# Attention steps taken in pairs, and the last feed-forward products in another order

### Which function is being tuned?

```python
# block 2, per layer: projections, then three attention branches
s = (einsum('bqhd,bkhd->bhqk', qn, k_nope) + einsum('bqhr,bkr->bhqk', qr, k_rope)) * scale
y_a = softmax(s) @ v                       # branch a: 8 heads, 256 keys
y_b = dilated_mixer(q_b, k_b, v_b)         # branch b: 3 groups of 4 heads, banded masks
s = einsum('bchd,bcnhd->bhcn', q_row, kg) * scale + bias
y_c = softmax(s) @ vg                      # branch c: 8 heads, bias from rpb
merged = g0 * (y_a @ w_pa) + g1 * (y_b @ w_pb) + g2 * (y_c @ w_pc)
x = x + merged @ w_o
h = rms_norm(x)                            # every layer of both blocks ends so
x = x + (silu(h @ w1) * (h @ w3)) @ w2     # 2816 wide
```

### What was edited?

`TURNS` groups the 24 steps: 2 and 3, 4 and 5, 6 and 7 of branch a and 16 and 17, 18 and 19 of branch c form pairs, every other step stays alone. TensorE does the scores, transposes and weighted products of a pair in one group, after the piece of the pair's last step; maxima, exponentials and scalings cover four heads. The low part of piece 14 is made ahead of the scaling, where it was made after it. In the last unit of the feed-forward the activation is transposed, rounded and subtracted by k tile of 128 into two PSUM banks, and the down products come in another order, with the next layer's first transposes between them.

```diff
+TURNS = [(0,), (1,), (2, 3), (4, 5), (6, 7)] + [(m,) for m in range(8, 16)] + \
+    [(16, 17), (18, 19), (20,), (21,), (22,), (23,)]
+TURN_ENDING = {steps[-1]: u for u, steps in enumerate(TURNS)}
...
+                def last_act_t(i):
+                    pe.wait_ge(*a_ready.by(L, i + 1))
+                    for kk, full in enumerate((end_t, at_full)):
+                        for t in range(NT):
+                            mm = nc.tensor.transpose(bank(TR + kk)[:, t * P:(t + 1) * P],
+                                                     mlp_act[:, t, kk * P:(kk + 1) * P], ident[:, :])
+                        mm.then_inc(full.sem, 1)
...
                     for t in range(NT):
                         down_bank((ah, al), 0, slot, 0, t, False, False)
-                    act_t(i)
-                    for t in range(NT):
-                        mm = down_bank((ah, al), 0, slot, 1, t, False, False)
-                    mm.then_inc(piece_used.sem, 1)
+                    last_act_t(i)
+                    down_bank((ah, al), 0, slot, 1, 0, False, False)
                     pe.wait_ge(*split_ready.by(L, q + 2))
-                    pe.wait_ge(*al_ready.by(L, i + 1))
-                    for n, t in ((0, 0), (0, 1), (1, 0)):
-                        down_bank((xh, xl), 6, end_slot, n, t, False, True).then_inc(acc_full.sem, 1)
+                    down_bank((xh, xl), 6, end_slot, 0, 0, False, True,
+                              (end_low.by(L, 1), al_ready.by(L, i + 1))).then_inc(acc_full.sem, 1)
+                    down_bank((xh, xl), 6, end_slot, 0, 1, False, True).then_inc(acc_full.sem, 1)
+                    down_bank((ah, al), 0, slot, 1, 1, False, False).then_inc(piece_used.sem, 1)
                     if after is not None:
                         norm1(after, (0, 1))
+                    down_bank((xh, xl), 6, end_slot, 1, 0, False, True).then_inc(acc_full.sem, 1)
                     down_bank((xh, xl), 6, end_slot, 1, 1, False, True).then_inc(piece_used.sem, 1)
...
-                    if m < STEPS - 1:
-                        attend(m)
+                    if m < STEPS - 1 and m in TURN_ENDING:
+                        attend(TURN_ENDING[m])
...
-                        scores(m + 1)
+                        scores(TURN_ENDING[m] + 1)
...
+                def last_act_high():
+                    act.wait_ge(*end_t.by(L, 1))
+                    nc.scalar.activation(xh[:, 6, :], bank(TR)[:, 0:SEQ], ACT.Copy).then_inc(end_high.sem, 1)
+                    act.wait_ge(*at_full.by(L, FFI))
+                    nc.scalar.activation(xh[:, 7, :], bank(TR + 1)[:, 0:SEQ], ACT.Copy).then_inc(ah_ready.sem, 1)
...
-                    if m + 1 < STEPS:
-                        softmax_exp(m + 1)
-                    if m == 17:
+                    if m + 1 < STEPS and m in TURN_ENDING:
+                        softmax_exp(TURN_ENDING[m] + 1)
+                    if m == 18:
...
+                def last_act_low():
+                    v.wait_ge(*end_high.by(L, 1))
+                    nc.vector.tensor_tensor(xl[:, 6, :], bank(TR)[:, 0:SEQ], xh[:, 6, :].bitcast(F32),
+                                            ALU.subtract).then_inc(end_low.sem, 1)
+                    v.wait_ge(*ah_ready.by(L, FFI))
+                    nc.vector.tensor_tensor(xl[:, 7, :], bank(TR + 1)[:, 0:SEQ], xh[:, 7, :].bitcast(F32),
+                                            ALU.subtract).then_inc(al_ready.sem, 1)
...
-                    if m < STEPS - 1:
+                    if m == STEPS - 1:
+                        break
+                    if u is not None:
                         probs_out()
-                    if m >= 1 and (m - 1) % 4 == 3 and m != 20:
-                        output((m - 1) // 4)
-                    if m + 1 < STEPS:
-                        row_max(m + 1)
...
+                        row_max(u + 1)
...
-                        elif m not in (1, 22):
-                            split_low(L, q + 2)
-                        unit_sums(m + 1)
-                        if m in (1, 22):
-                            split_low(L, 14 if m == 1 else 35)
...
+                    elif m != 22:
+                        split_low(L, q + 2)
+                    if u is not None:
+                        unit_sums(u + 1)
+                    if m == 22:
+                        split_low(L, 35)
```

More of the change, by code:

```diff
@@ L165, in block2_transposes @@
     for m in range(STEPS):
-        order.append((("pt", m), 2 if 8 <= m < 16 else 1))
+        if m in TURN_ENDING:
+            u = TURN_ENDING[m]
+            order.append((("pt", u), 2 if 8 <= m < 16 else len(TURNS[u])))
         order += {5: [("cq", 2)], 7: [("ck", 2)]}.get(m, [])
@@ L211, in build @@
         one_exp = sb("one_exp", [P, 1])
-        smax = sb("smax", [P, 4])
+        smax = sb("smax", [P, 8])
         den = sb("den", [P, 40])
@@ L263, in build @@
         cv = part(arena, 11776, NT, 512)
-        prob = part(arena, 12800, 768)
-        prob_t = part(arena, 13568, 768)
-        biased = part(arena, 14336, 768)
+        prob = part(arena, 12800, 1024)
+        prob_t = part(arena, 13824, 768)
+        biased = part(arena, 14592, 768)
+        biased_c = part(arena, 3072, 1024)
         fin = part(arena, 0, NT, D)
@@ L288, in build @@
         a_ready, at_full, ah_ready, al_ready = S["a_ready"], S["at_full"], S["ah_ready"], S["al_ready"]
+        end_t, end_high, end_low = S["end_t"], S["end_high"], S["end_low"]
         aq_ready, ak_ready = S["aq_ready"], S["ak_ready"]
@@ L368, in transposed, with heads_of_turn @@
             kind, _, j = step_kind(m)
-            return xf[:, :, :].rearrange("p a b -> p (a b)") if kind == "b" and j % 2 else prob_t
+            if kind == "b":
+                return xf[:, :, :].rearrange("p a b -> p (a b)") if j % 2 else prob_t
+            return xf[:, TURNS[TURN_ENDING.get(m, TURN_ENDING.get(m + 1))].index(m), :]
+        def heads_of_turn(u):
+            return [(step, hh) for step in TURNS[u] for hh in range(2)]
         def group_order(j):
@@ L532, in act_t, with down_bank @@
                     mm.then_inc(at_full.sem, 1)
-                def down_bank(left, k0, slot, n, t, start, stop):
+                def last_act_t(i):
[5 more added lines that the diff above has]
+                        mm.then_inc(full.sem, 1)
+                def down_bank(left, k0, slot, n, t, start, stop, ready=(None, None)):
                     for kk in range(2):
+                        if ready[kk] is not None:
+                            pe.wait_ge(*ready[kk])
                         mm = split_product(bank(ACC + 2 * n + t), *left, k0 + kk, t,
@@ L795, in _, with scores @@
                 transpose_k(L, TR2["bk_rest"] + 1, lambda t, k: stage[1][:, t, k * P:(k + 1) * P], (2, 3))
-                def scores(m):
-                    kind, t, j = step_kind(m)
-                    tq = slice(t * P, (t + 1) * P)
+                def scores(u):
+                    kind = step_kind(TURNS[u][0])[0]
                     if kind == "a":
[L802 to L806, removed]
+                        for i, (step, hh) in enumerate(heads_of_turn(u)):
+                            _, t, j = step_kind(step)
+                            mm = nc.tensor.matmul(bank(ACC + i // 2)[:, (i % 2) * SEQ:(i % 2 + 1) * SEQ],
+                                                  aq_t[0:A_QK, 2 * j + hh, t * P:(t + 1) * P],
+                                                  ak_t[0:A_QK, 2 * j + hh, :], start=True, stop=True)
                     elif kind == "c":
-                        for hh in range(2):
+                        for i, (step, hh) in enumerate(heads_of_turn(u)):
+                            _, t, j = step_kind(step)
                             rows = slice(64 * hh, 64 * hh + 64)
-                            mm = nc.tensor.matmul(bank(ACC + hh)[:, 0:SEQ],
-                                                  c_t[rows, j, tq], c_t[rows, 4 + j, :],
+                            mm = nc.tensor.matmul(bank(ACC + hh)[:, (i // 2) * SEQ:(i // 2 + 1) * SEQ],
+                                                  c_t[rows, j, t * P:(t + 1) * P], c_t[rows, 4 + j, :],
                                                   start=True, stop=True)
                     else:
+                        _, t, j = step_kind(TURNS[u][0])
+                        tq = slice(t * P, (t + 1) * P)
                         for place in (0, 2, 1):
@@ L824, in scores, with probs_t @@
                     mm.then_inc(s_full.sem, 1)
[L826 to L829, removed]
+                def probs_t(u):
+                    n = TR2["pt", u]
+                    pe.wait_ge(*unit_ready.by(L, u + 1))
+                    blocks = 6 if step_kind(TURNS[u][0])[0] == "b" else 4 * len(TURNS[u])
                     for b0 in range(0, blocks, 4):
@@ L832, in probs_t, with weighted @@
                                                     for b in range(b0, min(b0 + 4, blocks))])
-                def weighted(m):
```

(171 more changed lines are left out.)

13 lines of the change are left out of this document (7 added, 6 removed).

### What does the profiler show before the change?

How to read it: one execution, slowest core, us unless ns; L and a number is a source line. 1 busy time by engine, 2 the same in 40 slices (tenths; PEclk the granted TensorE clock), 3 DMA queues, 4 the chain that set the end, 5 groups by cost and what they waited for, 6 DMA issues and landing times.

```text
span 1567.4 us, 18687 instructions
## 1 busy us (share of the span) xinstructions
PE 1551.3 (99%) x7646; PEld 1271.1 (81%) x7646; DVE 1061.4 (68%) x1402; ACT 770.0 (49%) x900; POOL 40.1 (3%) x28
## 2 busy tenths in 40 slices
PE   8999999999999999999999999999999999999998
PEld 6888888888888888887777888888887777888886
DVE  5778556576875656976667876656866667776555
ACT  5646444356454444664345454444664345464443
POOL 0100000001000000000020100000000020100000
PEclk9999999999999999999999999999999999999999
DMA  8525555454355554434543555554534643555551
GB/s 308 201 97 211 188 188 189 168 185 157 112 210 188 188 188 151 168 134 162 139 147 131 190 189 189 185 190 148 172 136 156 153 144 124 208 204 189 181 192 58
DMA packets 54965, 267.24 MB, mean 171 GB/s; under 512 B 18784, under 2 KB 19936, under 8 KB 25056
## 3 DMA queue, kind: packets, MB, share of 16 engines
q1 hardware_dynamic: 41504, 262.02, 46.9%
q10 hardware_dynamic: 13376, 4.02, 1.8%
HBM read 264.98 MB, written 1.05 MB: 170 GB/s over the span
## 4 chain that ended last, share of the span: by engine, by line
PE 96%; DVE 2%; DMA 1%; ACT 0%; issue 0%; SPq 0%; DVEq 0%
PE psum L438 28%; PE psum L440 28%; PE psum L439 28%; PE psum L476 4%; PE psum L530 1%; PE psum L861 1%; PE psum L822 1%; PE psum L804 1%; PE psum L852 1%; PE psum L810 1%; DMA raw<-in_weights 1%; PE psum L660 0%; PE psum L644 0%; DVE xf L1355 0%; DVE xl L1361 0%
## 5 line engine op out<-in xcount | busy, mean ns | idle before, releaser
L1332 DVE TENSOR_TENSOR wl<-raw,wh 128x2048 fp32r<-128x2048 f32 (+1 forms) x247 | 555.0, 2250 | 270.8 <-ACT wh L944 267.7
L944 ACT ACTIVATE wh<-raw 128x2048 fp32r<-128x2048 f32 (+2 forms) x249 | 465.3, 1873 | 397.6 <-PE psum L440 390.2
L438 PE MATMUL psum<-wh,xh 128*128 128x512 f32 (+1 forms) x1632 | 646.1, 396 | 5.1 <-DVE xl L1361 3.3
L440 PE MATMUL psum<-wh,xl 128*128 128x512 f32 (+1 forms) x1632 | 632.2, 387 | 0.0
L439 PE MATMUL psum<-wl,xh 128*128 128x512 f32 (+1 forms) x1632 | 631.2, 387 | 0.0
L438 PEld LDWEIGHTS psum<-wh,xh 128*128 128x128 f32 x1632 | 306.6, 188 | 75.9 <-issue 15.0
L440 PEld LDWEIGHTS psum<-wh,xl 128*128 128x128 f32 x1632 | 306.5, 188 | 63.0
L439 PEld LDWEIGHTS psum<-wl,xh 128*128 128x128 f32 x1632 | 307.0, 188 | 57.4
L438 PE MATMUL psum<-wh,ah 128*128 128x512 f32 (+1 forms) x360 | 140.4, 390 | 0.0
L440 PE MATMUL psum<-wh,al 128*128 128x512 f32 (+1 forms) x360 | 139.3, 387 | 0.0
L439 PE MATMUL psum<-wl,ah 128*128 128x512 f32 (+1 forms) x360 | 139.3, 387 | 0.0
(11 more groups left out here) (176 smaller groups left out, 1085.5 us busy)
## 6 DMA issues: line engine op xcount, KB each, us to landing
raw<-in_weights SPq DMA_DIRECT2D x233, 1024.0 KB, 4.8
raw<-in_weights SPq DMA_DIRECT2D x10, 512.0 KB, 3.5
raw<-in_weights SPq DMA_DIRECT2D x4, 832.0 KB, 4.3
raw<-in_weights SPq DMA_DIRECT2D x12, 256.0 KB, 8.2
arena<-in_rpb ACTq DMA_DIRECT2D x32, 96.0 KB, 8.5
raw<-in_weights SPq DMA_DIRECT2D x2, 768.0 KB, 4.8
out<-arena SPq DMA_DIRECT2D x3, 256.0 KB, 3.1
x<-in_x SPq DMA_DIRECT2D x4, 128.0 KB, 3.3
```

The lines of the kernel that those rows point to most:

```text
L438: nc.tensor.matmul(dst, lh, right(wh, slot), start=start, stop=False)
L440: return nc.tensor.matmul(dst, ll, right(wh, slot), start=False, stop=stop)
L944: nc.scalar.activation(wh[:, slot, 0:n], raw[:, slot, 0:n], ACT.Copy).then_inc(high_ready.sem, 1)
L1332: nc.vector.tensor_tensor(wl[:, slot, 0:n], raw[:, slot, 0:n], wh[:, slot, 0:n].bitcast(F32), ALU.subtract).then_inc(split_ready.sem, 1)
```

### What were the times without the change?

| | before |
|---|---|
| measured, median of 3 | 1568.73 us |
| profiled execution, its own time | 1569.11 us |
| span of the profile | 1567.4 us |
| PE busy | 1551.3 us (99%) |
| DVE busy | 1061.4 us (68%) |
| ACT busy | 770.0 us (49%) |
| chain that ended last | PE 96%, DVE 2%, DMA 1% |
| granted TensorE clock, mean | 0.999 of full speed |

### What did the forecast say?

The prediction took TensorE to bound the kernel throughout. It summed 1568.7 - 3.7 (merged groups) - 2.0 (layer-end waits) + 2.2 (new wait for step 3's piece) = 1565.2 us, and predicted 1565.0 us, range 1561.0 to 1568.2.

### Faster or slower?

Run time stayed within half a per cent, down by 0.39%.

The changed kernel took 1562.80 us (median of 5 runs, 1561.83 to 1563.23) against 1568.59 us before in the same comparison: ratio 0.9961, 95% interval 0.9949 to 0.9972. It is 5.8 us faster. The spans of the two profiled executions differ by 6.0 us (1567.4 and 1561.4 us), so the traces can be read against each other.

A forecast was written before the change was run, and what follows sets the result against it.

The forecast's parts named there:

- TensorE bounds, and only its waits and drains pay: Whole kernel: TensorE is busy 99% of the span, so only what it stops waiting for or draining between streams pays.
- The next layer's first transposes, one bank of products (1.36 us) earlier, take the waits at the boundaries away: End of each feed-forward unit: earlier transposes and activation by halves remove most of 3.3 us of low-part waits; 2 us gained.
- Ten merged groups of small products: Attention, five groups per layer: gaps at three edges saved, somewhat more in branch c; 0.3 to 0.5 us each, about 3.7 together.
- A wait of 1.5 us ahead of weight piece 14: After the scores of steps 2 and 3: 4.4 us to the low part against 2.9 us of narrow piece; 2.2 us lost.
- Other pairs have two pieces' time for their softmax and hide it: Pairs other than steps 2 and 3: they have 11 us for their softmax and should hide it.
- The way to 1573 us: Most pairs: exponentials and scalings end over 0.8 us late, TensorE waits ten times; about 1573 us; slower by over 0.3% given 0.05.

### Why was the prediction right, and which of its terms were mis-sized?

**The outcome.** Forecast were 1565.0 us, within 1561.0 to 1568.2; measured were 1562.8 us, 2.2 us below the forecast and within the range. The higher chance (0.60) had been put on a change within 0.3%; the measured one is 0.39%, to which 0.35 was given. The main cause of the gain is the new end of the feed-forward: alone it made the kernel 3.2 us faster (1565.7 for 1568.9 us), over half of the whole. The pairs of attention steps alone gave 2.8 us (1566.1 us), and the two add up. "In the starts" means below: by the start of the same large product of TensorE, compared between two traces.

**TensorE bounds, and only its waits and drains pay: right.** TensorE does the same 7646 instructions before and after at 99% busy, and the whole difference of the spans, 6.0 us, is found again in the starts. The granted clock is 0.999 of full speed in both profiles.

**The next layer's first transposes, one bank of products (1.36 us) earlier, take the waits at the boundaries away: right, but put at 2.0 us where it is 3.45 us in the starts.** This is the term of the sum that was furthest off among the gains. I took a share of the 3.3 us that the profile gives for TensorE's seven waits for low parts. Five of the seven do lie at the boundaries (0.52, 0.52, 0.33, 0.51, 0.33, so 2.2 us), but each of them costs more in the starts than the profile counts as idle: 0.77 to 0.79 us for 0.52, and 0.56 us for 0.33. 0.16 us of that is the overlap with the last pass ahead of the wait, and the rest is the late successor of the product that waited. Five such make 3.45 us. The second wait of a boundary went with the first, since DVE's whole chain starts earlier. Splitting the last activation by k tile was rightly put down as what lets it arrive in time: with the activation transposed and split whole, the boundaries kept their gain, but each of the four last units of the feed-forward lost 0.36 to 0.39 us, 1.5 us in all.

**Ten merged groups of small products at 0.3 to 0.5 us, with a gap at each of three edges, 3.7 us in all: the mechanism right, the edges and the sizes not.** What a merge saves is changes between forms of small products. With the products of a pair interleaved step by step in the same place, 0.28 to 0.33 us came back at every group that changed twice more between 64-column products or 64-row scores and full transposes, and nothing where only transposes and 96-row scores alternate. So a group of branch a has two edges that cost, into and out of the weighted products with 64 columns, and not three: its last transpose is followed by the scores at the usual pace. With steps 2 and 3 apart, the two merges left in branch a moved the starts by 0.56 us against the kernel before, 0.28 us each. In branch c, where the scores have 64 rows too, there are four such edges, and two merges moved the starts by 1.44 us, 0.72 us each; four changes at 0.15 us account for 0.6 of it, and the rest stays open. Four at 0.72 and six at about 0.3 make 4.7 us. The Trainium skill, "TensorEngine Tiling (Array Packing)", section Key Properties, says "Changing tiling mode (not just tile) drains the TensorE"; the trace agrees, at about 0.15 us a change, and 96 rows behaved as the full array does.

**A wait of 1.5 us ahead of weight piece 14, because steps 2 and 3 have their scores together and only a narrow piece stands before it, 2.2 us lost in two layers: right in place, but DVE's chain was put too long, and DVE named alone where ACT came in too.** TensorE idles 1.06 us there and loses 1.3 us in the starts, against about 0.44 before, so 0.9 us more per layer and 1.7 in all. From the scores' end to the low part of the piece DVE needed 3.7 us (698.66 to 702.32) where 4.4 were forecast; the maxima for four heads took 1.23 us, not twice 0.68. ACT, which has four exponentials first, was then still copying the products of the piece before out of the banks that piece 14 needs, and TensorE started at 702.60. With steps 2 and 3 apart again, the wait went back to 0.18 us and each layer was 0.5 us shorter in the trace: this one pair costs more than it saves. In the measured time that is not separated from the change (1562.1 and 1562.8 us, intervals that overlap).

**Other pairs have two pieces' time for their softmax and hide it: right.** No wait for a pair's probabilities shows. The way to 1573 us, exponentials that end late at most pairs, did not happen: besides the two waits ahead of piece 14, only one of 0.82 us is new in the attention, where ACT was held by long issues of bias loads. It was in no term of the sum, and it is there in some of the profiled kernels and not in others.

**The sum with measured terms, in the starts:** 3.45 (boundaries) + 4.7 (merges) - 1.7 (piece 14) - 0.75 (the bias loads' wait) + 0.25 (start and small shifts) = 5.95 us, where the spans differ by 6.0. Against the forecast sum both gains were put too low, by 1.45 and 1.0 us, and the loss ahead of piece 14 too high by 0.5 us; the wait that was not forecast took 0.75 us of that back.

### What carries over to other kernels?

Where TensorE is 99% busy, compare the starts of the same products in two traces, and read them a few products behind each place. The profile's waits are too short there (0.52 us for 0.77 to 0.79 us lost), and it counts no idle time at the changes of form. Collect small products of one form, and put those that change the array's form (64 columns, 64 rows) side by side; what they wait for must then fit into the pieces that lie between, so check the narrow pieces one by one, for every engine that has to act on time, before pairing across them. At a layer's end, order the last products so that what opens the next layer's chain comes out early and products that depend on nothing new are left to fill it; then look whether what the earlier products need still arrives in time.

### What did the runs show of the hardware beyond that?

The scores with 64 rows run two heads side by side: in the kernel after the passes of two heads start 0.007 us apart and the next two 0.21 us later, while with 96 rows one pass starts 0.22 us after another. The eight passes of a pair in branch c take 1.06 us from their first start to the next large product (1286.72 to 1287.78), the eight with 96 rows in branch a 1.54 us (709.76 to 711.30). Moving one more step's scores into a group therefore shifts the large products behind it by 0.43 us in branch c, and by 0.87 us in branch a. The Trainium skill, "TensorEngine Tiling (Array Packing)", section Key Properties, says that different tiles can run products in parallel, and this agrees with it.

The record of a single pass behind another form can mislead. The large product behind 96-row scores is recorded with 0.58 us instead of 0.39, and it starts 0.03 us after the last score; the product behind it starts 0.42 us later, so that the two together are on the usual pace (0.45 us for 0.22 and 0.23). Behind a wait the successor is late as well: 0.31 us instead of 0.23 in the kernel after (702.60 to 702.91). The Trainium skill, "Perfetto Trace Analysis", section Tensor Engine Instruction (MATMUL, LD_WEIGHTS), says that the ends of TensorE's instructions are estimated. For both reasons starts were used here, some products behind the place in question.
